# Norming the second tile's rows one per three groups instead of one per two, from the last up-projection on

## The diff under test

The last two up-projection blocks (6 and 7) run all groups of the first half of the tokens, for both blocks, ahead of those of the second half. The row blocks of the next tile are turned after groups 88, 91, 94, ..., 109; square, root, scaling and load are tied to these numbers (three, two and one group ahead, and the load of the row two on behind the group itself). One weight load moves from group 88 to 92, as block 6 is read until group 91. The samples' columns of blocks 6 and 7 stay at groups 87 and 95.

```diff
@@ ffn_groups
-        if g < 2:
-            out += up(2 * g + 4) + up(2 * g + 5)
+        if g == 0:
+            out += up(4) + up(5)
+        if g == 1:
+            out += [("up", j, m, hf) for hf in range(2) for j in (6, 7) for m in range(4)]
...
+S_UP_AT = {7: 0, 15: 1, 23: 2, 31: 3, 55: 4, 63: 5, 87: 6, 95: 7}
+ROW_TURN_AT = {88 + 3 * c: c for c in range(NC)}
@@ TensorE, group n
-                    if u and n % 8 == 7:
-                        s_up(gr[1])
+                    if u and n in S_UP_AT:
+                        s_up(S_UP_AT[n])
...
-                    if gr[1] == 2 and gr[3] % 2 and not last:
-                        norm_T(("p", u + 1, "h", 4 * gr[2] + gr[3] // 2))
+                if n in ROW_TURN_AT and not last:
+                    norm_T(("p", u + 1, "h", ROW_TURN_AT[n]))
@@ ScalarE, group n
-                elif gr[1] == 2 and not last:
-                    k = NC * gr[2] + gr[3]
-                    if k == 0:
-                        square_x(("p", u + 1, "h", 0))
-                    if k % 2 == 0 and k < 14:
-                        square_x(("p", u + 1, "h", k // 2 + 1))
-                    if k % 2:
-                        turned(("p", u + 1, "h", k // 2), actT)
...
+                if not last:
+                    if n + 3 in ROW_TURN_AT:
+                        square_x(("p", u + 1, "h", ROW_TURN_AT[n + 3]))
+                    if n - 1 in ROW_TURN_AT:
+                        turned(("p", u + 1, "h", ROW_TURN_AT[n - 1]), actT)
@@ VectorE, group n
+                if n + 1 in ROW_TURN_AT and not last:
+                    key = ("p", u + 1, "h", ROW_TURN_AT[n + 1])
+                    if key[-1] == 0:
+                        dve.wait_ge(rowld.s, rowld.at(u + 1, "h"))
+                    scaled(key, xin[XI[key] % 2], rowg)
...
-                    if g == 2 and c % 2 == 0 and not last:
-                        if ch == 0 and c == 0:
-                            dve.wait_ge(rowld.s, rowld.at(u + 1, "h"))
-                        key = ("p", u + 1, "h", 4 * ch + c // 2)
-                        scaled(key, xin[XI[key] % 2], rowg)
@@ GpSimd, group n
-                if n % 8 == 0 and n < 120:
+                if n % 8 == 0 and n < 120 and n != 88:
                     loads(WP("up", 3) + n // 8)
+                if n == 92:
+                    loads(WP("up", 3) + 11)
...
-                if gr[0] == "dn" and gr[1] == 2 and gr[3] % 2 == 0 and not last:
-                    c = 4 * gr[2] + gr[3] // 2
-                    root(("p", u + 1, "h", c), 0, NI["p", u + 1, "h", c])
+                if n + 2 in ROW_TURN_AT and not last:
+                    key = ("p", u + 1, "h", ROW_TURN_AT[n + 2])
+                    root(key, 0, NI[key])
@@ SyncE, group n
-                    if gr[0] == "dn" and gr[1] == 2 and gr[3] % 2 == 0 and n < 108:
-                        load_x(("p", u + 1, "h", 4 * gr[2] + gr[3] // 2 + 2))
+                    if ROW_TURN_AT.get(n, NC) + 2 < NC:
+                        load_x(("p", u + 1, "h", ROW_TURN_AT[n] + 2))
```

More of the change, by code:

```diff
@@ L1452, in scalar_program @@
                         s_turned(("s", "f"))
-                    if u and n % 8 == 7:
-                        s_gate_row(("s", "up", gr[1]), AF.Square, d_out, "s", "up", gr[1])
-                elif gr[1] == 2 and not last:
-                    k = NC * gr[2] + gr[3]
-                    if k == 0:
-                        square_x(("p", u + 1, "h", 0))
-                    if k % 2 == 0 and k < 14:
-                        square_x(("p", u + 1, "h", k // 2 + 1))
-                    if k % 2:
-                        turned(("p", u + 1, "h", k // 2), actT)
+                    if u and n in S_UP_AT:
+                        j = S_UP_AT[n]
+                        s_gate_row(("s", "up", j), AF.Square, d_out, "s", "up", j)
                 elif gr[1] == 3:
@@ L2015, in vector_program @@
             for n, gr in enumerate(GR):
+                if n + 1 in ROW_TURN_AT and not last:
[3 more added lines that the diff above has]
+                    scaled(key, xin[XI[key] % 2], rowg)
                 if gr[0] == "up":
                     relu2(*gr[1:])
-                    if u and n % 8 == 7:
-                        s_relu2(gr[1])
+                    if u and n in S_UP_AT:
+                        s_relu2(S_UP_AT[n])
                 elif gr[1] < 3:
                     g, ch, c = gr[1:]
-                    if g == 2 and c % 2 == 0 and not last:
-                        if ch == 0 and c == 0:
-                            dve.wait_ge(rowld.s, rowld.at(u + 1, "h"))
-                        key = ("p", u + 1, "h", 4 * ch + c // 2)
-                        scaled(key, xin[XI[key] % 2], rowg)
                     summed(g, ch, c)
```

## What the kernel has to compute

```python
h = _rmsnorm(x, g_mix)
proj = h @ w_in                    # retention, convolution and cross-attention branches follow
...
x = x + merged @ w_out
h2 = _rmsnorm(x, g_ffn)
x = x + jnp.square(jax.nn.relu(h2 @ w_up)) @ w_down
...
y_prompt = _rmsnorm(hp, g_final)   # the samples run through the same layer with a state
                                   # and a memory cache of their own
```

## The kernel as it stood

| | |
|---|---|
| time, median of 3 | 1605.55 us (1605.03 to 1607.12) |
| profiled execution | 1604.35 us, span of the slowest core 1602.8 us |
| spans of the 8 cores | 1592.1 to 1602.8 us |
| busy PE / DVE / ACT / POOL | 1465.2 / 809.4 / 586.6 / 559.7 us |
| chain that ended last | PE 76%, DMA 7%, DVE 6%, issue 5% |
| in that chain, `xin<-xp` row loads | 3% |

### Profiler output for the unedited kernel

How to read it: one execution, slowest core, us unless ns; L and a number is a source line. 1 busy time by engine, 2 the same in 40 slices (tenths; PEclk the granted TensorE clock), 3 DMA queues, 4 the chain that set the end, 5 groups by cost and what they waited for, 6 DMA issues and landing times.

```text
span 1602.8 us, 28838 instructions; the slowest of 8 cores (1592.1 to 1602.8 us)
## 1 busy us (share of the span) xinstructions
PE 1465.2 (91%) x9526; PEld 756.2 (47%) x9526; DVE 809.4 (50%) x1474; ACT 586.6 (37%) x982; POOL 559.7 (35%) x590
## 2 busy tenths in 40 slices
PE   2899979989998688999979998889999998999998
PEld 1456435544543443445434565454445454444443
DVE  3455676464642443444445355776554235444345
ACT  2222275662421353342443221675734124302102
POOL 2665446460443110111114574467435431000001
PEclk9899999999999898999979999999999999999999
DMA  9577762646888789999967673346355156535422
GB/s 234 97 161 122 116 119 35 130 77 145 169 212 172 174 173 172 180 169 179 165 171 173 151 149 66 69 87 119 54 118 87 29 96 143 84 58 80 64 43 112
DMA packets 168630, 198.59 MB, mean 124 GB/s; under 512 B 7662, under 2 KB 152302, under 8 KB 168314
## 3 DMA queue, kind: packets, MB, share of 16 engines
q0 software_dynamic: 92544, 106.31, 44.2%
q1 hardware_dynamic: 75946, 90.45, 18.7%
HBM read 265.68 MB, written 39.31 MB: 190 GB/s over the span
## 4 chain that ended last, share of the span: by engine, by line
PE 76%; DMA 7%; DVE 6%; issue 5%; ACT 3%; POOL 2%; SPq 0%; DVEq 0%; ACTq 0%; POOLq 0%
PE ps L470 63%; PE ps L750 4%; DMA xin<-xp 3%; DMA wbuf<-w_in 2%; DMA S32s<-sret 2%; DVE td L1740 1%; PE ps L568 1%; PE ps L580 1%; PE ps L956 1%; PE ps L991 1%; POOL ta L2180 1%; PE ps L888 1%; DVE yv L1725 1%; ACT v_bf L1291 1%; DVE xs L1484 1%
## 5 line engine op out<-in xcount | busy, mean ns | idle before, releaser
L470 PE MATMUL ps<-actT,wbuf 128*128 128x512 bf16 x2304 | 527.2, 387 | 14.2 <-DMA wbuf<-w_in 4.7
L470 PE MATMUL ps<-wbuf,actT 128*128 128x512 bf16 x1536 | 355.9, 382 | 12.4 <-ACT ta L1352 3.4
L470 PEld LDWEIGHTS ps<-actT,wbuf 128*128 128x128 bf16 x2304 | 224.9, 99 | 289.8 <-issue 41.6
L470 PE MATMUL ps<-wbuf,rT 128*128 128x512 bf16 x1024 | 232.6, 384 | 3.7 <-ACT e_s L1155 3.6
L470 PEld LDWEIGHTS ps<-wbuf,actT 128*128 128x128 bf16 x1536 | 148.2, 98 | 180.0 <-issue 21.9
L1987 DVE SCALAR_TENSOR_TENSOR rT<-ps,ta 128x512 bf16<-128x512 f32 x128 | 88.6, 692 | 164.4 <-ACT ta L1450 164.4
L470 PEld LDWEIGHTS ps<-wbuf,rT 128*128 128x128 bf16 x1024 | 98.3, 99 | 122.6 <-issue 13.2
L1450 ACT ACTIVATE ta<-ps 128x512 f32<-128x512 f32 x128 | 76.4, 597 | 207.5 <-PE ps L470 207.5
L2114 POOL TENSOR_TENSOR Ab<-wtab,chant 128x1152 bf16<-128x1152 bf16 x64 | 133.8, 2121 | 47.3 <-PE ps L750 35.7
L2007 DVE TENSOR_TENSOR merged<-ps,merged 128x512 f32<-128x512 f32 x128 | 88.1, 690 | 113.9 <-PE ps L470 112.9
L1740 DVE TENSOR_TENSOR td<-ps,cs 128x512 f32<-128x512 f32 x128 | 79.7, 684 | 15.8 <-PE ps L470 10.3
(11 more groups left out here) (236 smaller groups left out, 1887.9 us busy)
## 6 DMA issues: line engine op xcount, KB each, us to landing
wbuf<-w_in POOLq DMA_DIRECT2D x40, 1024.0 KB, 13.9
S32s<-sret SPq DMA_DIRECT2D x32, 512.0 KB, 7.3
srs<-S32s SPq DMA_DIRECT2D x32, 512.0 KB, 7.5
wbuf<-w_up POOLq DMA_DIRECT2D x16, 1024.0 KB, 12.4
wbuf<-w_dn POOLq DMA_DIRECT2D x16, 1024.0 KB, 9.8
xin<-xp SPq DMA_DIRECT2D x24, 512.0 KB, 7.5
Kb<-ck POOLq DMA_DIRECT2D x16, 512.0 KB, 10.1
Vb<-cv POOLq DMA_DIRECT2D x16, 512.0 KB, 11.8
```

The lines of the kernel that those rows point to most:

```text
L470: ins = pe.matmul(out, lhsT(kc), rhs(kc), start=kc == 0, stop=kc == 7)
```

## On the chip

Run time stayed within half a per cent, down by 0.32%.

The changed kernel takes 1600.89 us (median), the kernel before 1606.41 us in the same comparison: ratio 0.9968, 95% interval 0.9957 to 0.9979, some 5 us faster. Disturbed executions, in which one die ran at a lower clock, are left out of every ratio here.

A forecast was written before the change was run, and what follows sets the result against it. The prediction took TensorE to bound the stage, waiting on row loads: 13.2 us idle plus some 6 us of clock made 19 us, less a quarter, giving 1591 us, range 1580 to 1602.

The forecast's parts named there:

- the pacing: First tile's feed-forward stage: two alternating row buffers need 11 us or more per two rows; old order grants about 7 to 10.
- 19 us to win: TensorE from 795 to 840 us: 13.2 us idle plus some 6 us of lowered clock, all on the path.
- 13.2 us of idle time: TensorE's idle time from 795 to 840 us, where the second tile's rows are normed, counted as winnable.
- some 6 us of clock: Winnable clock loss: TensorE's 31.79 us busy from 795 to 840 us, times 0.19, at granted clock 0.81.
- so ScalarE should mostly find its row there: Six groups per two rows grant 10.4 us bare, about 14 with samples, and start nine groups earlier, so rows arrive in time.
- the quarter deducted for the rest: A quarter taken off the 19 us, as the DMA share is already 0.96 in the stage ahead, where loads now partly fall.
- some waiting returns: Loads moved into the busy DMA stage bring back some waiting as late sample caches or rows; covered by deducting a quarter.
- The other side that was named: Loads delay sample caches and states, ScalarE's squares hold the up groups' evictions: 1610 us; chance of slower 0.07.

## Afterwards

### Why the prediction had the direction right and the size wrong

**Main cause of the outcome.** The change gained 0.3%, because turning the second tile's rows one per three groups from group 88 on, instead of one per two from group 97, removed only the smaller of two stops of TensorE in the first tile's feed-forward stage and shortened the larger a little. The smaller lasted 2.2 to 4.3 us on the eight cores, the larger 9.1 to 10.3 us before and still 7.1 to 9.0 us after. The stretch from up block 6 to the end of that stage went from 118.4 to 112.6 us. The larger stop stayed because the row load issued at group 97 took 16.8 us on the slowest core, 15.0 to 16.8 on the eight: it stood behind 1 MB of sample states in SyncE's queue, while a 1 MB weight block issued at group 96 and sample caches, all in GpSimd's queue, took the DMA engines: 0.71 MB in the 5 us after the state store was issued, against 0.02 MB of SyncE's queue. With that block issued at group 104 and the next at 108, and nothing else altered, the same load took 7.8 to 11.0 us, the stretch 105.8 us, and the kernel 0.9919 of the time before instead of 0.9968.

**Borne out in part: the pacing.** The prediction held that two row buffers with a load, square, root and scaling in each round need more than two groups per row. The spacing does matter: with one row per two groups from the same early start the stretch was 125.4 us and the kernel 0.4% slower than before the change; with one per three it was 112.6 us. But in that run, too, the long wait (16.0 us) was for the row load that stood behind the sample states: its buffer was free 8 us before the load was issued. So the larger stop goes with that place in the queue, and the round of two buffers can explain only the smaller. The half-row order with the moved weight load, and the rows as before, gave 1.0013 of the time before: by itself it gains nothing.

**Borne out in part: that there were 19 us to win.** The prediction counted 13.2 us of idle time and some 6 us of clock. The run with the two weight blocks later shows 12.6 us of it (118.4 less 105.8) to be recoverable with all transfers still made; how much of the rest is, the runs do not say.

**Wrong: "so ScalarE should mostly find its row there", and the quarter deducted for the rest.** The prediction put 14 to 15 us, 19 less a quarter, where the stretch gave 5.8. It took 8.2 us, the median of all row loads of the execution, for every load of this stage, and so 11 us for two rows against some 14 us that six groups grant. Four of the six loads behaved like that (7.5 to 9.1 us), two did not (16.8 and 13.9 us); with 16.8 us the round takes some 20 us by the prediction's own sum, more than the 14 granted. The longer of the two stopped TensorE for as long as the larger stop before (9.0 us against 9.2): ScalarE waited 15.1 us, TensorE did 3.97 us of work in 13, and ran at a granted clock of 0.93 in the 57 us behind it, by estimate some 13 of the 19 us together. The prediction named the cost ("some waiting returns") but sized it by a share instead of asking which load meets which block. The diff and the trace before had what was needed: the larger stop of the old kernel followed the row load issued at 796.1 us, 10.4 us long, right behind the two states (9.3 and 10.2 us) and while a weight block was in flight (issued at 788.1 us, landed 12.0 us later). The load ahead of the smaller stop took 7.6 us, less than that median; it was issued only when its buffer came free, at 822.5 us. And the change moved one block from group 88 to 92, four groups ahead of the next at 96, so that both were issued among the row loads.

**Not counted: what stands ahead of a row in its queue.** With the loads of rows 2 to 7 cut to 16 of 1024 columns, the kernel before still needed 114.0 us for the stretch and the changed one 107.6: an 8 KB row took 11.5 us to land, about as long as the two states just ahead of it (11.1 and 12.2 us), with a weight block and sample caches in flight; with nothing in flight ahead of them the same three took 4.0, 3.3 and 4.8 us. With row loads issued ahead of the states, the row that had been late was waited for 1.9 us, and the next one, now behind them, took 17.0 us. Later weight blocks helped more (6.8 us) than this order (3.0 us); with them the states, too, took 7.5 and 8.3 us instead of 10.3 and 15.5.

The Trainium skill, page "DMA: Bandwidth & Descriptors", section "Issuing engines are not separate DMA queues", says that DMAs started from different engines end on the same 16 DMA engines and interleave there. The trace agrees in this: with a block issued by GpSimd beside it, the same load of SyncE's took 16.8 us, and without it 9.0, on the profiled cores.

**The other side that was named.** The prediction feared that the squares would hold the evictions of the up groups. At three groups per row they did not: the first 16 groups of the stretch, the up groups, took 36.1 us against 36.2 before. At two per row they did, 43.9 us.

**Left open.** The experiment moved two weight blocks together, and the block at group 92 was not moved; what each does by itself was not tried. Nor was one row per two groups with the weight blocks later, or one per three without the early start, so what the spacing gives by itself, and what the start, is not shown.

### What to carry to other kernels

A load that an in-order engine waits for has to be placed by what is in flight when it is issued, not by its median: list the bulk transfers group by group, and keep the large blocks with a distant deadline away from the few that are needed within some groups. One late row among eight kept 6.8 of the 12.6 us that proved recoverable, so ask which stops are left and how long each is, not how much load has been spread. When a profile of the slowest core shows no gain, measure the changed stage on every core between the same two instructions: here the stage gained 5.8 us while the profiled spans were 1602.8 and 1603.5 us.

### What the runs showed of the hardware

The same three transfers in a row on SyncE's queue, a 512 KB state store, a 512 KB state load and a row load cut to 8 KB, were met twice in one execution of the changed kernel with cut rows. With nothing of GpSimd's queue in flight when the store was issued, they landed like this (KB, us from issue to landing):

```profile
srs<-S32s SPq DMA_DIRECT2D x1, 512.0 KB, 3.3
S32s<-sret SPq DMA_DIRECT2D x1, 512.0 KB, 4.8
xin<-xp SPq DMA_DIRECT2D x1, 8.0 KB, 4.0
```

With a weight block issued 4.6 us ahead of the store, and two caches 6.3 and 3.6 us ahead, all still in flight, they took 11.1, 12.2 and 11.5 us. The block before that had landed 3 us before the store was issued. A transfer of 8 KB thus took about as long as the 512 KB ahead of it, either way: what is in flight counted for more than its own size. The size counted too: as a full 512 KB row the same load took 16.8 us in the changed kernel.

While GpSimd's queue had such a backlog, SyncE's moved next to nothing at first: in the 5 us behind the state store 0.02 MB against 0.71 in the changed kernel, and 0.01 against 0.75 in the kernel before. The Trainium skill, page "DMA: Bandwidth & Descriptors", section "Two DMAs through the same engine are not ordered", says that within one queue of one DMA engine descriptors start in order. The trace fits that.
